# Layer 0's input norm computed on token rows, with scaled tiles turned around and inside the first product

### What is the reference?

```python
h_res = concatenate([meta, x], axis=1)              # (1, 272, 1024)
for l in range(2):
    h = rmsnorm(h_res, g_mix[l])                    # h_res * rsqrt(mean(h_res**2) + 1e-6) * g
    z = h @ w_in[l]                                 # (1024, 1792): qa ka va qb kb vb uc
    ...                                             # two attentions and a pooling on z
    h_res = h_res + mix @ w_out[l]
    h = rmsnorm(h_res, g_ffn[l])
    h_res = h_res + ffn(h)                          # l = 0: SwiGLU; l = 1: top-2 of 8 experts
```

### Which lines change?

The norm of layer 0's input is computed on the rows as loaded, with a sum of squares along each row: row tile 0 on ScalarE, row tile 1 and the meta rows on VectorE. The scaled rows (unit_rows) are turned by TensorE as tiles "xs": three ahead of the first product, the other five inside it, each ahead of a contraction tile. ScalarE takes the rounded high part from PSUM with the gain as its scale, VectorE the low part. The unscaled tiles "xt", which X needs for the residual, are turned in twos behind the projections qa2, qa3, ka0 and va0 and copied by ScalarE. The distance matmul and what VectorE makes of it stand behind the projection qa1. GpSimd rounds and splits the first weight unit. The later constants and parameters are loaded behind the first weight chunk. The unscaled rows now lie where the bias tile is put later, so the load of the bias also waits for the last xt tile.

The diff, without the new semaphores, the small buffers and the shifted counts of semaphores in later norms:

```diff
@@ -236,20 +246,28 @@
     def add(key):
-        held = key[0] in ("o", "ms")
+        held = key[0] in ("o", "ms", "xt", "dist") or key == ("z", 0, "qa0")
         b = 6 + turn[1] % 2 if held else turn[0] % 6
         turn[held] += 1
         used[b] += 1
         of[key] = (b, used[b])
-    for k in range(KT):
-        add(("xt", k))
-    add(("dist",))
+    for k in range(AHEAD):
+        add(("xs", k))
     for l in range(DEPTH):
-        add(("ms", l, 0))
+        if l:
+            add(("ms", l, 0))
         waiting = None
         for name in PROJECTIONS:
             add(("z", l, name))
+            if l == 0 and name == PROJECTIONS[0]:
+                for k in range(AHEAD, KT):
+                    add(("xs", k))
+            if l == 0 and name in BESIDE:
+                for k in range(2):
+                    add(("xt", 2 * BESIDE.index(name) + k))
+            if l == 0 and name == "qa1":
+                add(("dist",))
             if waiting:
@@ -396,6 +414,8 @@
             return nc.alloc_sbuf_tensor_at(name, shape, dt, offset=region + 4 * at)
+        unit_rows = place("unit_rows", [P, 3, D], sizes[0])
         bias = place("bias", [P, N_BIAS, T], 0)
...
@@ -467,8 +489,9 @@
         arena_at[0] = 0
-        x_rows = part([P, 2, D])
-        x_meta = part([P, D])
+        x_rows = place("x_rows", [P, 2, D], 0)[:, :, :]
+        x_meta = place("x_meta", [P, D], 2 * D)[:, :]
         arena_at[0] = attention_end
...
@@ -690,7 +723,7 @@
         def _(sp):
-            sp.dma_start(x_meta[0:N_META, :], meta_tokens).then_inc(x_loaded, 16)
+            sp.dma_start(x_meta[0:N_META, :], meta_tokens).then_inc(meta_loaded, 16)
             sp.dma_start(x_rows, x[0].rearrange("(t p) d -> p t d", p=P)).then_inc(x_loaded, 16)
@@ -705,7 +738,14 @@
                 return w_down[0, k0 * P:k1 * P, c * CW:(c + 1) * CW].rearrange("(k p) n -> p k n", p=P)
+            def later_constants():
+                sp.dma_start(cst[:, N_FIRST_CONST:N_CONST], consts[:, N_FIRST_CONST:N_CONST]).then_inc(
+                    all_consts_loaded, 16)
+                sp.dma_start(par[:, N_FIRST:N_PARAM], params[:, N_FIRST:N_PARAM]).then_inc(params_loaded, 16)
             for n, chunk in enumerate(CHUNKS):
+                if n == 1:
+                    later_constants()
                 if n >= TRUNK_RING and CHUNKS[n - TRUNK_RING][0] == "out":
@@ -798,13 +838,18 @@
                         w.append(unit(chunk, q))
+                    if norm_no == 0 and k + AHEAD < KT:
+                        turn_scaled(k + AHEAD)
                     pe.wait_ge(h_rounded, norm_no * KT + k + 1)
                     for part_ in range(2):
                         pe.matmul(o[:, t0:T], w[q][part_][:, m, 0:P], hi[:, k, t0:T],
                                   start=k == 0 and part_ == 0, stop=False)
                 for k in range(KT):
                     q, m = divmod(k, SLOTS)
-                    pe.wait_ge(h_split, norm_no * KT + k + 1)
+                    if norm_no:
+                        pe.wait_ge(h_split, (norm_no - 1) * KT + k + 1)
+                    else:
+                        drained(pe, ("xs", k))
                     ins = pe.matmul(o[:, t0:T], w[q][0][:, m, 0:P], lo[:, k, t0:T], start=False, stop=k == KT - 1)
@@ -815,33 +860,43 @@
                 o = open_job(key) if k == 0 else ps[bank_of[key][0]]
-                pe.wait_ge(squared, (2 * l + which) * KT + k + 1)
+                pe.wait_ge(squared, (2 * l + which - 1) * KT + k + 1)
                 ins = pe.matmul(o[:, t0:T], const("mean_d"), H[:, k, t0:T], start=k == 0, stop=k == KT - 1)
                 if k == KT - 1:
                     close(ins, key)
             ident = const("ident")
-            pe.wait_ge(x_loaded, 32)
+            def turn_tokens(o, meta, rows, k):
+                cols = slice(k * P, (k + 1) * P)
+                pe.transpose(o[:, 0:16], meta[0:N_META, cols], ident[0:N_META, 0:N_META])
+                pe.transpose(o[:, 16:144], rows[:, 0, cols], ident)
+                return pe.transpose(o[:, 144:272], rows[:, 1, cols], ident)
+            def turn_scaled(k):
+                half = k // (KT // 2)
+                pe.wait_ge(meta_scaled, half + 1)
+                for t in range(2):
+                    pe.wait_ge(rows_scaled[t], half + 1)
+                close(turn_tokens(open_job(("xs", k)), unit_rows[:, 2, :], unit_rows[:, 0:2, :], k), ("xs", k))
             pe.wait_ge(consts_loaded, 16)
-            for k in range(KT):
-                key = ("xt", k)
+            for k in range(AHEAD):
+                turn_scaled(k)
+            def turn_two(first):
+                pe.wait_ge(meta_loaded, 16)
+                pe.wait_ge(x_loaded, 16)
+                for k in (first, first + 1):
+                    close(turn_tokens(open_job(("xt", k)), x_meta, x_rows, k), ("xt", k))
+            def distances():
+                pe.wait_ge(dist_loaded, 48)
+                key = ("dist",)
                 o = open_job(key)
-                cols = slice(k * P, (k + 1) * P)
-                pe.transpose(o[:, 0:16], x_meta[0:N_META, cols], ident[0:N_META, 0:N_META])
-                pe.transpose(o[:, 16:144], x_rows[:, 0, cols], ident)
-                close(pe.transpose(o[:, 144:272], x_rows[:, 1, cols], ident), key)
-                if k >= 2:
-                    mean_square(0, 0, k - 2)
-            for k in range(KT - 2, KT):
-                mean_square(0, 0, k)
-            pe.wait_ge(dist_loaded, 48)
-            key = ("dist",)
-            o = open_job(key)
-            close(pe.matmul(o[0:N_BIAS, 0:N_DIST], tab[0:N_BUCKETS, :], hot[0:N_BUCKETS, :], start=True, stop=True),
-                  key)
-            pe.wait_ge(all_consts_loaded, 16)
+                close(pe.matmul(o[0:N_BIAS, 0:N_DIST], tab[0:N_BUCKETS, :], hot[0:N_BUCKETS, :], start=True,
+                                stop=True), key)
             def project(l, name):
@@ -950,10 +1005,17 @@
                     project(l, name)
+                    if l == 0 and name in BESIDE:
+                        turn_two(2 * BESIDE.index(name))
+                    if l == 0 and name == "qa1":
+                        pe.wait_ge(all_consts_loaded, 16)
+                        pe.wait_ge(params_loaded, 16)
                     if waiting and normed(waiting):
                         head_square(l, waiting)
                     elif waiting:
                         transpose_values(l, waiting)
+                    if l == 0 and name == "qa1":
+                        distances()
                     waiting = name if normed(name) or name in VALUES else None
...
@@ -1225,19 +1287,17 @@
         def _(act):
-            n_first = CONST_COLS["eps"][0] + 1
-            act.dma_start(cst[:, 0:n_first], consts[:, 0:n_first]).then_inc(consts_loaded, 16)
-            act.dma_start(par[:, :], params).then_inc(params_loaded, 16)
+            act.dma_start(cst[:, 0:N_FIRST_CONST], consts[:, 0:N_FIRST_CONST]).then_inc(consts_loaded, 16)
+            act.dma_start(par[:, 0:N_FIRST], params[:, 0:N_FIRST]).then_inc(gains_loaded, 16)
             act.dma_start(tab[0:N_BUCKETS, :], bias_table).then_inc(dist_loaded, 16)
             act.dma_start(hot[0:N_BUCKETS, :], onehot).then_inc(dist_loaded, 16)
             act.dma_start(mrow[0:N_BIAS, :], mask_row).then_inc(dist_loaded, 16)
-            act.dma_start(cst[:, n_first:N_CONST], consts[:, n_first:N_CONST]).then_inc(all_consts_loaded, 16)
             eps = const("eps")
             def square_of(l, which, k):
                 t0 = first_token(l) if which else 0
-                drained(act, ("mix", l, k) if which else ("down", k) if l else ("xt", k))
+                drained(act, ("mix", l, k) if which else ("down", k))
                 nc.scalar.activation(H[:, k, t0:T], X[:, k, t0:T], ACT.Square).then_inc(squared, 1)
@@ -1254,8 +1314,34 @@
             load_table(ACT.Sqrt)
-            for k in range(KT):
-                square_of(0, 0, k)
+            def first_norm():
+                act.wait_ge(meta_summed, 1)
+                nc.scalar.activation(row_std[0:N_META, 2:3], row_sum[0:N_META, 2:3], ACT.Sqrt, bias=eps[0:N_META],
+                                     scale=1.0 / D).then_inc(meta_std, 1)
+                act.wait_ge(x_loaded, 16)
+                nc.scalar.activation(unit_rows[:, 0, :], x_rows[:, 0, :], ACT.Square,
+                                     accum_out=row_sum[:, 0:1]).then_inc(rows_summed, 1)
+                act.wait_ge(rows_summed, 2)
+                nc.scalar.activation(row_std[:, 0:2], row_sum[:, 0:2], ACT.Sqrt, bias=eps,
+                                     scale=1.0 / D).then_inc(rows_std, 1)
+                act.wait_ge(rows_inverse, 1)
+                for half in range(2):
+                    cols = slice(half * WIDE, (half + 1) * WIDE)
+                    nc.scalar.activation(unit_rows[:, 1, cols], x_rows[:, 1, cols], ACT.Copy,
```

(100 more changed lines are left out.)

### Where does the old version spend its time?

How to read it: one execution, slowest core, us unless ns; L and a number is a source line. 1 busy time by engine, 2 the same in 40 slices (tenths; PEclk the granted TensorE clock), 3 DMA queues, 4 the chain that set the end, 5 groups by cost and what they waited for, 6 DMA issues and landing times.

```text
span 1509.0 us, 22814 instructions
## 1 busy us (share of the span) xinstructions
PE 1434.7 (95%) x7750; PEld 1231.4 (82%) x7750; DVE 1183.4 (78%) x1485; ACT 1015.0 (67%) x1347; POOL 107.5 (7%) x107
## 2 busy tenths in 40 slices
PE   6989899999988899999999999999999999999994
PEld 5878899999877788788878878878878878887883
DVE  5767555544867599988989989989899988898984
ACT  4465444433564487788787787777878778878772
POOL 0470000000153010000000000000000000000001
PEclk8989999999998999999999999999999999999997
DMA  9800595545310699999999999999999999999942
GB/s 320 199 1 1 220 369 186 170 166 189 112 56 1 226 401 393 395 396 392 394 395 392 377 358 392 365 359 394 382 349 391 375 366 377 381 364 367 393 157 99
DMA packets 207320, 438.27 MB, mean 290 GB/s; under 512 B 7000, under 2 KB 55300, under 8 KB 207256
## 3 DMA queue, kind: packets, MB, share of 16 engines
q1 hardware_dynamic: 200400, 412.18, 75.2%
q0 software_dynamic: 6304, 23.78, 4.5%
q10 hardware_dynamic: 552, 1.47, 0.3%
HBM read 420.54 MB, written 16.87 MB: 290 GB/s over the span
## 4 chain that ended last, share of the span: by engine, by line
PE 64%; issue 3%; DVE 3%; ACT 1%; DMA 0%; POOLq 0%; DVEq 0%; POOL 0%; ACTq 0%
PE bank L1162 14%; PE bank L1160 14%; PE bank L1161 13%; PE bank L1187 6%; PE bank L1189 6%; PE bank L1188 6%; PE bank L1172 1%; ACT w_hi L1428 1%; DVE te_lo L1796 0%; PE bank L1128 0%; PE bank L979 0%; PE bank L982 0%; PE bank L981 0%; DMA ring<-y_scratch,row_u 0%; DVE hid_lo L1853 0%
## 5 line engine op out<-in xcount | busy, mean ns | idle before, releaser
L1757 DVE TENSOR_TENSOR w_lo<-ring,w_hi 128x1024 fp32r<-128x1024 f32 x672 | 798.6, 1220 | 97.2 <-ACT w_hi L1428 82.6
L1428 ACT CAST w_hi<-ring 128x1024 fp32r<-128x1024 f32 x672 | 699.4, 1053 | 172.5 <-PE bank L1162 94.6
L1160 PE MATMUL bank<-w_hi,te_hi 128*128 128x512 f32 x896 | 353.4, 394 | 1.4 <-issue 1.4
L1162 PE MATMUL bank<-w_hi,te_lo 128*128 128x512 f32 x896 | 350.0, 391 | 0.0
L1161 PE MATMUL bank<-w_lo,te_hi 128*128 128x512 f32 x896 | 349.0, 389 | 0.0
L1162 PEld LDWEIGHTS bank<-w_hi,te_lo 128*128 128x128 f32 x896 | 168.2, 188 | 35.8
L1160 PEld LDWEIGHTS bank<-w_hi,te_hi 128*128 128x128 f32 x896 | 168.3, 188 | 35.3 <-issue 1.6
L1161 PEld LDWEIGHTS bank<-w_lo,te_hi 128*128 128x128 f32 x896 | 168.4, 188 | 34.2
L1187 PE MATMUL bank<-w_hi,hid_hi 128*128 128x512 f32 x448 | 179.2, 400 | 2.3 <-DVE hid_lo L1853 2.3
L1521 DVE TENSOR_TENSOR t_lo<-ring,t_hi 128x1024 fp32r<-128x1024 f32 (+1 forms) x87 | 102.9, 1198 | 98.2 <-ACT t_hi L1253 98.1
L1189 PE MATMUL bank<-w_hi,hid_lo 128*128 128x512 f32 x448 | 176.9, 395 | 0.0
(11 more groups left out here) (219 smaller groups left out, 1805.0 us busy)
## 6 DMA issues: line engine op xcount, KB each, us to landing
ring<-in_w_exp_gate SPq DMA_DIRECT2D x112, 1024.0 KB, 7.7
ring<-in_w_exp_up SPq DMA_DIRECT2D x112, 1024.0 KB, 7.9
ring<-in_w_exp_down SPq DMA_DIRECT2D x112, 1024.0 KB, 7.6
ring<-in_w_in SPq DMA_DIRECT2D x14, 1024.0 KB, 8.3
ring<-in_w_ffn_gate SPq DMA_DIRECT2D x11, 1024.0 KB, 11.9
ring<-in_w_ffn_up SPq DMA_DIRECT2D x11, 1024.0 KB, 11.0
x_scratch<-work POOLq DMA_DIRECT2D x2, 4352.0 KB, 27.7
ring<-in_w_out SPq DMA_DIRECT2D x8, 1024.0 KB, 6.2
```

Source lines behind the costliest of these rows:

```text
L1160: pe.matmul(o[:, :], te_hi[:, k, :], hi[:, cols], start=k == 0, stop=False)
L1162: ins = pe.matmul(o[:, :], te_lo[:, k, :], hi[:, cols], start=False, stop=k == KT - 1)
L1428: nc.scalar.copy(w_hi[:, n % SLOTS, :], unit_weights(n)).then_inc(unit_rounded, 1)
L1757: V.tensor_tensor(w_lo[:, n % SLOTS, :], unit_weights(n), w_hi[:, n % SLOTS, :].bitcast(F32), ALU.subtract).then_inc(unit_split, 1)
```

### What were the times without the change?

| | |
|---|---|
| three runs | 1509.78, 1512.08, 1513.97 us; median 1512.08 |
| profiled execution | 1510.53 us, span 1509.0 us, mean granted clock 0.979 |
| TensorE (PE) busy | 1434.7 us, 95% of the span |
| VectorE (DVE) busy | 1183.4 us, 78% |
| ScalarE (ACT) busy | 1015.0 us, 67% |
| GpSimd (POOL) busy | 107.5 us, 7% |
| weight stream queue | 412.18 MB, 75.2% of the 16 DMA engines' time |

### What did the forecast say?

TensorE was taken to bound the kernel, waiting at the head for one chain. Its stream starting 8.5 us earlier, less 4.0 us put back, gave a net gain of 4.5 to 5: 1507.0 us expected, between 1502.5 and 1511.0.

### Faster or slower?

The edit hardly moved the run time (-0.23%).

| | before | changed |
|---|---|---|
| median of 18 runs | 1510.2 us (1508.84 to 1513.97) | 1507.66 us (1505.19 to 1510.38) |
| profiled execution | 1510.53 us, span 1509.0 | 1505.8 us, span 1504.2 |
| ratio | | 0.9977, 95% interval 0.9970 to 0.9983 |

The ratio compares all runs of the two kernels and corresponds to 3.5 us, with an interval of 2.6 to 4.5 us; the medians lie 2.5 us apart. The two profiled executions lie 4.7 us apart, so the traces show more than the runs as a whole.

A forecast was written before the change was run, and what follows sets the result against it.

The forecast's parts named there:

- The start of the stream: Head of the program: first product at 13.5 us, eleven microseconds earlier; second projection near 22.5, 8.5 us earlier.
- The row chain: Ahead of the first product: sums, root, reciprocal, scaling and three turned tiles end near 12.6 us, just ahead of GpSimd.
- Why the tokens land earlier: Loads at the head: without 1.2 MB of parameters and constants sharing the DMA, tokens at about 6 us for 8.29.
- What is put back: Behind the second projection's start: eight unscaled tiles at 0.43 to 0.6 us each, distance matmul under 1 us: 4.0 us.
- ScalarE's copies: Beside the tiles and distance matmul put back: ScalarE's copies and VectorE's work should hide behind TensorE.
- The rival: At the head: first chunk still near 14 us, product at 19, second projection 29.5, ScalarE stalls about 1.5: 1516; slower: 0.08.
- Net gain 4.5 to 5: Whole kernel: second projection 8.5 us earlier, less 4.0 us put back in TensorE's stream, net 4.5 to 5 us.

### Why was the prediction right in its mechanism, and too large in the total?

**The start of the stream: right, in part by errors that cancelled.** The forecast had tokens at about 6 us, the first weight chunk at 9, GpSimd done at 13.5, the first product at 13.5 and the second projection at 22.5. Measured: 6.9, 10.3, 13.8, 14.38 and 22.67 us, the last for 31.07 before. The landings came 0.9 and 1.3 us later than estimated, and GpSimd's rounding took 1.04 us where up to 2.34 had been allowed. The first product started 0.9 us late, but it took 8.3 us where 9 to 10 had been estimated at the low clock: nearly all of its last eight matmuls already ran at the higher clock, and the eight took 1.35 us for 2.16 before. One of the five scaled tiles also stood ahead of it, during the 0.6 us between 13.8 and 14.38. The row chain ended ahead of GpSimd, as said: TensorE waited 1.72 us for the split of the first weights.

**Why the tokens land earlier: not borne out in the changed kernel.** The forecast put it down to the 1.2 MB of constants and parameters that shared the DMA with them. With these loads issued ahead of the weights again the changed kernel had its tokens at 6.7 us, no later than the 6.9 and 7.5 us of its own two traces. In the kernel before, moving the loads brought the tokens from 8.3 to 7.0 us. What moves the tokens stays open; the first weight chunk is what the loads delay in the changed kernel, by 2.9 us.

**What is put back: right.** Eight unscaled tiles and the distance matmul were put at 4.0 us. The stretch from the second to the last projection grew by 3.5 us (47.4 to 50.9). Before the change the first seven matmuls of that stretch still ran at the lower clock, which cost it 0.7 us there, so what was put in is about 4.2 us. With the eight tiles alone left out (X filled with other values) the stretch was 47.7 us and the median 1502.8 us, so 3.2 us are the tiles', and the distance matmul takes 0.84. ScalarE's copies hid: in that stretch no wait of TensorE is put down to ScalarE.

**The rival: it did not happen.** A first chunk that still lands near 14 us, with stalls on ScalarE, would have made 1516 us. The chunk landed at 10.3. With the constants and parameters issued ahead of the weights again it landed at 13.2, but the first product followed at 17.2 and not at 19, as the rounding takes 1.04 us; the second projection started at 24.8 us, and the kernel took 1509.7 us: even then no slower than before (1510.9 beside it).

**The main cause.** The kernel is faster because TensorE's unbroken stream of projections starts 8.4 us earlier, of which 3.5 us go to the turning and the distance matmul that had stood ahead of it; 4.9 us are left at the end of the projections and 5.0 to 5.3 us at layer 1's first product, in two traces of each kernel (380.1 and 380.1 us before, 374.8 and 375.1 after). Some 0.8 us of the 8.4 are the clock's, which rose inside the first product. The rest comes because the chain of averaged tiles ahead of it is gone: 16.1 us from the tokens to the first product, now 7.5. The parts, by layer 1's first product: loads moved behind the first weight chunk in the kernel before 1.3 us, the norm on rows with the loads as before 2.7 us, both together 5.0 to 5.3. Together they give more than their sum: with the norm on rows TensorE waits for the first weight chunk, which the moved loads bring 2.9 us earlier, while the old chain waits for the tokens, which they bring only 1.25 us earlier.

**The step that failed: "Net gain 4.5 to 5", taken as the gain of the total.** The traces have it (spans 1509.0 and 1504.2 us), the runs as a whole have less: medians 2.5 and 3.5 us lower in two sets, ratios 3.5 us (2.6 to 4.5) and 3.8 us (2.3 to 5.3). That the forecast of 1507.0 us came close to 1507.66 is in part luck: it started from 1512.08, the median of three runs, where 18 runs gave 1510.2, and took off a gain of 5.1 us where the medians have 2.5.

Holding TensorE back ahead of the first product, with nothing else changed, moved layer 1's start by 9.1 to 9.4 us and the total by 8.3 us in the medians and 10.7 by the ratios, with an interval of about 8 to 14, so a third of a shift is not lost behind. What does differ from run to run is the clock granted in light stretches: 32 small matmuls ahead of the first expert took 3.81, 5.44 and 6.71 us in three traces, with a mean granted clock of 1.00, 0.69 and 0.55. The last of these traces, of the kernel without the eight tiles, started layer 1 at 371.7 us, 3.1 us ahead of the changed kernel, and began the first expert's products at 519.9, 0.2 us behind it. From there to the end all eight traces take 984.3 to 985.2 us. The changed kernel's profiled executions, 1505.8 us twice, are on the fast side of their sets. That the runs which were not traced lose the missing 1 to 2 us in such light stretches is argued, not shown. With the constants issued ahead of the weights again, the trace was 2.7 us ahead of before at layer 1 and the ratio only 0.3 us (1.7 faster to 1.1 slower). Why the kernels with the new head gain less in the medians than in their traces stays open.

### What carries over to other kernels?

When a prologue is shortened, ask which landing becomes the next to be waited for, and send that load first: here the two halves of the change gave 1.3 and 2.7 us alone and 5.0 to 5.3 together. Work that is moved out of an idle prologue into a full TensorE stream costs nearly its whole time there (3.2 us for eight tiles that take 0.48 us each); compare the start of the stream and its length, not the start alone. A gain of 5 us in 1,500 that is clean in the traces can still be 3.5 in the runs, so take the base from many runs as well.

### What did the runs show of the hardware?

In the first 21 us of the changed kernel the matmuls run at the lower clock while the profile's row says that the full one is granted. The stretch from 14 to 22 us:

```profile
14.00:22.00 8.00, 8.00 (x34) 6.81 (x34) 4.49 (x8) 4.04 (x7) 0.00 (x0) 1.00 1.09 348
```

and matmuls of 272 columns in its timeline, early and late in the first product, then in the second projection:

```profile
20.13 0.43 PE L845 MATMUL bank<-h_hi_mix,t_hi 128*128 128x272 f32 x1
20.35 0.43 PE L845 MATMUL bank<-h_hi_mix,t_lo 128*128 128x272 f32 x1
...
22.80 0.29 PE L827 MATMUL bank<-h_hi_mix,t_lo 128*128 128x272 f32 x1
22.93 0.29 PE L828 MATMUL bank<-h_lo,t_hi 128*128 128x272 f32 x1
```

They start 0.22 to 0.23 us apart at 20 us and 0.13 us apart at 22.8, with 1.00 granted throughout: the lower level, 1.2 GHz, ahead of the step at about 21.7 us and 2.4 GHz behind it. TensorE had worked since 13.82 us, with 0.25 us idle ahead of each turned tile and without a gap from 19.53 us on. So at the head of this kernel the distance between starts tells the clock, not the row. The Trainium skill, "TensorE: Matmul & The Clock Gate", in the section "Wait — 56ns, not 53.3ns?", gives the start-to-start time of back-to-back matmuls on a cold array as the columns over 1.2 GHz. For 272 columns this makes an estimate of 0.227 us, and the trace agrees: from 20.13 to 21.26 us five steps took 1.13 us.

GpSimd's two operations on the same 128 x 1024 unit differ widely: the cast took 1.04 us, as on ScalarE (1.03), the subtraction of two inputs 2.34 us, where VectorE took 1.23. The Trainium skill, "GPSIMD Engine Reference", section "4. When to use GPSIMD", has two-input operations about twice as slow as on VectorE and one-input ones near line rate. This trace agrees on the first, with 1.9 times; on the second it has only that the cast takes as long as on ScalarE.
